# Giving up TensorE's filler products at the ends of two expert layers and at the start of the first dense layer

## The edit

Five numbers go to zero or away: the ten products ahead of `scatter(3)` (in both expert layers), the 16 of `renewed` behind the first expert layer, and the 34 and the six between tiles behind the second. These are 76 of the kernel's matmuls. All other calls of the helpers stay.

```diff
                         gathered_rows(c - 1)
-                claim(0, counted=False)
-                stay_awake(10)
                 scatter(3)
                 n.next("st", 3)
...
             moe(0)
-            renewed(16, by_half=False)
+            renewed(0, by_half=False)
...
             moe(1)

-            sums_turned(34, 6, by_half=False)
+            sums_turned(0, 0, by_half=False)
             swiglu()
```

## What the kernel has to compute

```python
def first_block(...):
    for layer in range(DEPTH):
        ...
        x = post_norm(x, mixed @ w_o[layer], ln_mix_g[layer], ln_mix_b[layer])
        moe_out = hier_moe(x, w_group[layer], b_group[layer], w_router[layer], b_router[layer],
                           w_gate[layer], w_up[layer], w_down[layer])
        x = post_norm(x, moe_out, ln_ffn_g[layer], ln_ffn_b[layer])
    return x

def second_block(x, ...):
    for layer in range(DEPTH):
        x = x + 0.5 * swiglu(rms_norm(x, ffn_pre_norm[layer]),
                             ffn_pre_w_gate[layer], ffn_pre_w_up[layer], ffn_pre_w_down[layer])
        ...
```

## The kernel as it stood

| | |
|---|---|
| median of 3 runs (lowest, highest) | 1708.75 us (1707.36, 1713.34) |
| profiled execution, its own time | 1707.48 us |
| its span, from first to last instruction | 1705.8 us |
| mean granted TensorE clock | 0.998 |
| TensorE busy | 1659.9 us (97%), 9812 matmuls |
| VectorE busy | 1067.7 us (63%) |
| ScalarE busy | 904.9 us (53%) |

### Its profile

The page is one execution under the profiler, slowest core; times in us unless marked ns, Lnnn a source line. Parts: engine busy times, 40 slices in busy tenths (PEclk is TensorE's granted clock), DMA queues, the critical chain, the costliest instruction groups (busy, mean ns, idle before and its releaser), DMA issues.

```text
span 1705.8 us, 24997 instructions
## 1 busy us (share of the span) xinstructions
PE 1659.9 (97%) x9812; PEld 1445.6 (85%) x9812; DVE 1067.7 (63%) x1412; ACT 904.9 (53%) x1295; POOL 82.7 (5%) x128
## 2 busy tenths in 40 slices
PE   8999999998999999999999999999999999999998
PEld 8997999878978998778888987888888888988886
DVE  7766577878556778775555466554555456655554
ACT  6555546766556467654445666444544445454443
POOL 8000030003000300000000000000000000000000
PEclk9999999999999999999999999999999999999999
DMA  8540768975305779846565334656465655555652
GB/s 264 162 148 26 257 201 270 332 261 163 110 1 200 253 246 338 269 144 197 173 200 176 106 130 149 198 171 209 161 197 172 202 169 179 191 170 173 199 182 89
DMA packets 236919, 317.13 MB, mean 186 GB/s; under 512 B 5609, under 2 KB 210752, under 8 KB 236832
## 3 DMA queue, kind: packets, MB, share of 16 engines
q1 hardware_dynamic: 234256, 309.09, 55.3%
q0 software_dynamic: 2576, 6.83, 1.5%
HBM read 314.84 MB, written 1.06 MB: 185 GB/s over the span
## 4 chain that ended last, share of the span: by engine, by line
PE 87%; DVE 6%; ACT 4%; issue 1%; DMA 1%; DVEq 0%; SPq 0%; ACTq 0%
PE PB L394 16%; PE PB L396 16%; PE PB L395 16%; PE Y L394 8%; PE Y L396 8%; PE Y L395 8%; PE PB L660 2%; PE PB L662 2%; PE PB L661 2%; DVE LO L1865 2%; ACT HI L1204 1%; PE Y L882 1%; PE PB L597 1%; PE PB L768 1%; PE PB L481 1%
## 5 line engine op out<-in xcount | busy, mean ns | idle before, releaser
L1865 DVE TENSOR_TENSOR LO<-RAW,HI 128x1024 fp32r<-128x1024 f32 (+3 forms) x320 | 373.1, 1211 | 133.6 <-ACT HI L1204 133.1
L1204 ACT ACTIVATE HI<-RAW 128x1024 fp32r<-128x1024 f32 (+3 forms) x320 | 311.4, 1024 | 78.0 <-PE Y L396 33.3
L394 PE MATMUL PB<-HI,XTH 128*128 128x512 f32 (+2 forms) x848 | 309.0, 364 | 2.5 <-DVE XTL L1914 1.4
L396 PE MATMUL PB<-HI,XTL 128*128 128x512 f32 (+2 forms) x848 | 307.8, 363 | 0.0
L395 PE MATMUL PB<-LO,XTH 128*128 128x512 f32 (+2 forms) x848 | 307.7, 363 | 0.0
L2053 DVE TENSOR_TENSOR LO<-RAW,HI 128x1024 fp32r<-128x1024 f32 x166 | 196.6, 1222 | 116.3 <-ACT HI L1371 97.2
L394 PE MATMUL PB<-XTH,HI 128*128 128x256 f32 x720 | 205.8, 286 | 5.1 <-DVE XTL L1885 2.2
L395 PE MATMUL PB<-XTL,HI 128*128 128x256 f32 x720 | 203.7, 283 | 0.0
L396 PE MATMUL PB<-XTH,LO 128*128 128x256 f32 x720 | 203.7, 283 | 0.0
L394 PEld LDWEIGHTS PB<-HI,XTH 128*128 128x128 f32 x848 | 160.0, 189 | 28.3 <-issue 1.8
L396 PEld LDWEIGHTS PB<-HI,XTL 128*128 128x128 f32 x848 | 160.0, 189 | 25.0
(11 more groups left out here) (492 smaller groups left out, 2807.7 us busy)
## 6 DMA issues: line engine op xcount, KB each, us to landing
RAW<-in_ffn_pre_w_gate SPq DMA_DIRECT2D x22, 1024.0 KB, 5.4
RAW<-in_ffn_pre_w_up SPq DMA_DIRECT2D x22, 1024.0 KB, 7.3
RAW<-in_ffn_pre_w_down SPq DMA_DIRECT2D x22, 1024.0 KB, 5.0
RAW<-in_ffn_post_w_gate SPq DMA_DIRECT2D x22, 1024.0 KB, 5.4
RAW<-in_ffn_post_w_up SPq DMA_DIRECT2D x22, 1024.0 KB, 7.4
RAW<-in_ffn_post_w_down SPq DMA_DIRECT2D x22, 1024.0 KB, 5.0
AR<-in_w_gate SPq DMA_DIRECT2D x18, 1024.0 KB, 6.6
RAW<-in_w_down SPq DMA_DIRECT2D x18, 1024.0 KB, 5.3
```

What stands on the lines that cost most here:

```text
L394: pe.matmul(out_ap, ah, bh, start=start, stop=False)
L396: return pe.matmul(out_ap, al, bh, start=False, stop=stop)
L1204: act.activation(HI[:, slot, half], raw[:, half], ACT.Copy).then_inc(s["w_hi"], 1)
L1865: ins = dve.tensor_tensor(LO[:, slot, c], raw_of(n.u)[0][:, c], HI[:, slot, c].bitcast(F32), ALU.subtract)
```

## On the chip

New time over old: 1.0026, so close to no change.

| | before | after |
|---|---|---|
| median of 19 runs each (lowest, highest) | 1708.75 us (1705.62, 1713.34) | 1713.29 us (1708.25, 1718.92) |
| ratio of the two, 95% interval | | 1.0026 [1.0018, 1.0034] |
| profiled execution, its own time | 1707.48 us | 1713.66 us |
| its span, mean granted clock | 1705.8 us, 0.998 | 1712.0 us, 0.987 |
| TensorE busy, matmuls | 1659.9 us, 9812 | 1652.4 us, 9736 |

What follows compares the result with a forecast made beforehand. TensorE, with 87% of the chain, was taken to bound the kernel. +1.9 us in A and +0.7 in B made +2.6: 1710.1 us from 1707.48, and 1711.3 with the median's 1.3 us; range 1708 to 1715.

Steps and rivals of the forecast that it cites:

- The clock falls in A and B, before the transposes: Without the fillers, TensorE's clock was forecast to drop to half in both stretches before their transposes begin.
- A: Stretch at the end of the first expert layer, through layer 1's projections; forecast +1.9 us, bounds +0.55 and +3.1.
- B: Stretch from the end of the second expert layer into the first dense layer; forecast +0.7 us, bounds +0.25 and +1.85.
- Rivals 1 and 2: Clock falls in neither stretch, giving 1708.1 us, chance 0.07; or in B alone, giving 1708.8 us, chance 0.07.
- the stop of 5.7 us: In A, TensorE was forecast to stand still from 383.4 to 389.1 without the fillers, making the clock fall.
- `scatter` 0.66 us earlier: In A, without the ten products, scatter's second pair and the norm behind it were to come 0.66 us earlier.
- A's first projection 0.55 us later: Slow transposes in A were to start ScalarE's chain, and so the first projection, 0.55 us later, at 394.3.
- C = 3.4 us in A, +1.9 us: A's sum: 0.55 us later projection plus 1.7 us of slow dense work, less 0.33 us of absorbed wait.
- C: How long the clock stays low once dense work is back; taken as 3.4 us, bounds about 0.5 and 5.7.
- B: +0.25 in ScalarE's chain, C/2 against 1.25 us of slack, +0.7: Slow transposes delay ScalarE's chain 0.25 us; slow dense products lose 1.7 us, 0.45 over the slack before 754.25.
- The sum, +2.6 us, measured +4.5 (3.1 to 5.8): Both stretches together were forecast to cost +2.6 us, with bounds +0.8 and +4.9.
- Rival 3: Low clock outlasts any stretch seen, past 5.9 us of dense work: over 0.3% slower, 1715 us at 7 us; chance 0.14.

Runs made afterwards that it cites:

- a26_only: Kernel before without the ten products ahead of scatter(3) in the first expert layer and the 16 of renewed: ratio 1.0024 [1.0014, 1.0034], +4.1 us.
- a26_fill4: a26_only with four products on old data put behind the 16 transposes, ahead of layer 1's projections: ratio 1.0005 [0.9993, 1.0017] to before, +0.9 us.
- s10_only: Kernel before without the ten products ahead of scatter(3) in both expert layers; the 16, 34 and six stay: ratio 1.0003 [0.9992, 1.0014].
- b50_only: Kernel before without the second expert layer's ten products ahead of scatter(3), the 34 and the six: ratio 1.0005 [0.9995, 1.0015], +0.9 us.
- all76_again: The whole change run once more, against the kernel before: ratio 1.0029 [1.0019, 1.0040], +5.0 us.
- r16_only: Kernel before without only the 16 products of renewed behind the first expert layer: ratio 1.0016 [1.0005, 1.0027], +2.7 us.
- b40_only: Kernel before without only the 34 and the six products behind the second expert layer: ratio 1.0003 [0.9994, 1.0012], +0.5 us.
- f6_scatter: Kernel before with six products instead of ten ahead of scatter(3) in both expert layers: ratio 0.9995 [0.9985, 1.0004], -0.9 us.
- all76_fill: The whole change plus eight later filler products, four behind the first stretch's transposes and four in the second stretch: ratio 1.0021 [1.0008, 1.0034] to before, +3.6 us.

## Review

### Why the prediction held, point by point

- **The clock falls in A and B, before the transposes**: right, in every profile in which the 16 or the 40 were gone. The Trainium skill's rule on the clock gate (TensorE: Matmul & The Clock Gate, section HAM oscillation) agrees with these rows: behind waits of 5.17 and 8.90 us the next burst began at 0.50. Rivals 1 and 2 are out. Not right in all profiles is what the fall was put down to, the stop of 5.7 us. Where the ten were gone too, the clock fell while `scatter` still ran in seven of thirteen places (in A in the change's first profile, a26_only, a26_fill4 and s10_only, in B in s10_only, b50_only and all76_again), behind the pause of 1.56 us. The long stop alone is enough as well: r16_only and b40_only kept the ten, and fell 3.2 and 2.4 us after `scatter`'s end.
- **`scatter` 0.66 us earlier**: measured 0.62 (12.34 for 12.96), and 0.65 at the next router where the clock held (f6_scatter). The start, forecast for 381.2, was 381.13 in an execution 0.19 us ahead.
- **A's first projection 0.55 us later**: measured 0.65.
- **C = 3.4 us in A, +1.9 us**: the size varied with the moment. Five profiles with both of A's parts gone: C nothing in two (A +0.7), and 2.9, 3.4 and 3.8 us in three (+1.5, +1.7, +1.9). The forecast stands at the upper end of these; their mean is 1.3.
- **B: +0.25 in ScalarE's chain, C/2 against 1.25 us of slack, +0.7**: 0.25 in four profiles, and in all 0.3 (three profiles, C = 2.1 to 2.7) to 0.9 (one, C = 4.3). b50_only's +0.9 and b40_only's +0.5 are in line.
- **The sum, +2.6 us, measured +4.5 (3.1 to 5.8)**: too small, and 2.6 lies outside the interval. That the time lies in the range of 1708 to 1715 is in part luck: its upper side was room for a C of up to 5.7 us in both places, and no profile has over 3.8 in A or 4.3 in B. What filled the room was something that the sum put at nothing: what follows A. The largest term that was missing is the router of the second layer. I took everything behind A as TensorE's work that only shifts; but it holds a low stretch of its own that is short or four times as long by the moment at which the fall meets it. A long one costs 4.2 us and stood in two of the five profiles of the change and of a26.
- **What makes up the 4.5 us**: two fifths of 4.2 is 1.7 us, and A's mean 1.3 and B's 0.4 with it make 3.4 us. The late piece of w_ukv adds 0.6 in both profiles of the change; why it came late only there is open. That the change moves the second router towards the border is shown by the distances above; that a long stretch comes two times in five is not, since five profiles are few. The runs' low time fits (a26 18 us above before, of which A holds 10 to 14). A further fall, at 1421 at the start of the last layer's projections, costs 1.3 us in six profiles (r16_only, b50_only, the first and third of a26, and both kernels with later fillers), in none of before's or the change's; one at 481 cost all76_fill 3 us. The rest is open.
- **Rival 3**, more than 5.9 us of low clock in dense work at both places: in no profile.
- **Removals as independent**: the forecast gave `stay_awake(10)` in B nothing. That holds with the 34 gone (b50_only's B stands where b40_only's does), but with the 34 kept (s10_only) a pause of 1.56 us was enough for a fall, and slowed fillers held the transposes back by 1.6 us.

### What to carry to other kernels

Products on old data in a wait cost nothing only while they end before what is waited for, at half clock too; where the clock can fall, a filler of many products is itself a delay, and a few just before the dense work (four behind the transposes here) won back about 3 of the 4.1 us that twenty-six ahead of the norm were worth, by ratios with wide intervals. Price a stop by what follows it: the same stop of 8 us cost 0.25 us where a slack of 1.25 us lay behind it. And look for thin stretches further on, since a shift of a microsecond can move them against the clock's falls; so take several profiles, for one alone showed A at 0.7 us where the nine runs of that kernel lost four in all.

### What was not expected of the hardware

- Low stretches came in lengths of 3.4, 6.8, 10.2, 13.7 and 17.1 us and in nothing between, in fourteen profiles (the idle end of the kernel left out). In nine of them the falls at the two routers stood 351.57 us apart, though A between them was shorter or longer by up to 1.5 us.
- A pause of 1.56 us ahead of eight products was enough for a fall (s10_only, 384.4 and 729.2, within these eight), while with a pause of 0.18 us (f6_scatter) it held, and in the profile of before 6 us with 2.22 us of work in them passed at 1.00.
- At half clock full work didn't always bring the clock back soon. In the profile of after, 18 products of 512 columns back to back from 530.18 ran at half clock until 536.2, 6 us; in A the same kernel got it back at 392.8 behind 16 transposes alone, and in all76_again the same 16 (390.73 to 394.4) didn't bring it back, which took until 399.35. The Trainium skill, TensorE: Matmul & The Clock Gate, Part 4: PE-mode transpose, has transposes not count as a busy engine in the same way; the row of A (388.94 to 392.6, then 1.00 with no other product) speaks against it.
